# Second attention's rotary: one VectorE write doubled by ScalarE, and both token halves copied by ScalarE

**Trace summary.** One profiled execution on the slowest core, in us unless ns is written; L12 is line 12 of the kernel. 1 busy time (PEld: TensorE's weight loads), 2 busy tenths in 40 slices (PEclk: granted clock), 3 DMA queues, 4 the chain that ended last, 5 costly groups with the idle time before them and its releaser, 6 DMA issues. The chain is left out here.

```text
span 2188.0 us, 30026 instructions
## 1 busy us (share of the span) xinstructions
PE 2077.9 (95%) x10677; PEld 1752.7 (80%) x10685; DVE 1291.4 (59%) x1872; ACT 952.2 (44%) x1691; POOL 991.2 (45%) x723
## 2 busy tenths in 40 slices
PE   7999999889998999999999988889999999999997
PEld 7888877778786788888888867769998888887886
DVE  4443604867347734434379797789997864225532
ACT  4333215566224434343445654248884445444011
POOL 2333434544246688888840312210003469885344
PEclk9999999999999999999999999999999999999999
DMA  5233412353622122222244424210001111333331
GB/s 164 77 98 110 144 54 48 66 130 54 159 58 90 29 57 68 77 68 77 68 159 147 147 85 138 97 30 1 1 1 34 39 36 46 113 97 106 106 125 77
DMA packets 185892, 179.49 MB, mean 82 GB/s; under 512 B 27556, under 2 KB 147088, under 8 KB 184336
## 3 DMA queue, kind: packets, MB, share of 16 engines
q1 hardware_dynamic: 157568, 107.51, 16.9%
q10 hardware_dynamic: 19216, 46.99, 5.8%
q0 software_dynamic: 8960, 23.07, 4.8%
HBM read 150.81 MB, written 49.81 MB: 92 GB/s over the span
## 5 line engine op out<-in xcount | busy, mean ns | idle before, releaser
L1222 POOL TENSOR_SCALAR w_hi<-w_raw 128x1024 fp32r<-128x1024 f32 x67 | 76.3, 1138 | 465.6 <-issue 309.5
L1364 PE MATMUL gemm<-h_hi,w_hi 128*128 128x512 f32 x688 | 271.4, 395 | 5.5 <-POOL h_lo L1276 5.5
L1366 PE MATMUL gemm<-h_hi,w_lo 128*128 128x512 f32 x688 | 268.1, 390 | 0.0
L1365 PE MATMUL gemm<-h_lo,w_hi 128*128 128x512 f32 x688 | 267.8, 389 | 0.0
L968 POOL TENSOR_TENSOR w_lo<-wsum,w_hi 128x512 fp32r<-128x512 f32 x160 | 214.5, 1341 | 100.2 <-ACT w_hi L1841 92.1
L1841 ACT ACTIVATE w_hi<-wsum 128x512 fp32r<-128x512 f32 x171 | 108.2, 633 | 184.0 <-POOL wsum L959 97.7
L968 POOL TENSOR_TENSOR w_lo<-w_raw,w_hi 128x512 fp32r<-128x512 f32 x86 | 117.5, 1366 | 137.9 <-ACT w_hi L1841 133.5
L1225 POOL TENSOR_TENSOR w_lo<-w_raw,w_hi 128x1024 fp32r<-128x1024 f32 x67 | 166.2, 2481 | 5.6
L1446 PE MATMUL gemm<-h_hi,w_hi 128*128 128x512 f32 x416 | 162.0, 390 | 0.7 <-issue 0.7
L1448 PE MATMUL gemm<-h_hi,w_lo 128*128 128x512 f32 x416 | 161.8, 389 | 0.0
L1447 PE MATMUL gemm<-h_lo,w_hi 128*128 128x512 f32 x416 | 161.8, 389 | 0.0
(11 more groups left out here) (494 smaller groups left out, 5366.8 us busy)
## 6 DMA issues: line engine op xcount, KB each, us to landing
w_raw<-in_w_in SPq DMA_DIRECT2D x60, 512.0 KB, 4.0
down_sums<-in_ffn_w_down POOLq DMA_DIRECT2D x24, 768.0 KB, 7.2
w_raw<-in_ffn_w_gate SPq DMA_DIRECT2D x22, 512.0 KB, 4.0
w_raw<-in_ffn_w_up SPq DMA_DIRECT2D x22, 512.0 KB, 4.1
w_raw<-down_sums SPq DMA_DIRECT2D x44, 256.0 KB, 2.7
w_raw<-in_ffn_w_down SPq DMA_DIRECT2D x44, 256.0 KB, 2.9
w_raw<-in_w_out SPq DMA_DIRECT2D x16, 512.0 KB, 3.8
sig_spill<-quad ACTq DMA_DIRECT2D x5, 1024.0 KB, 3.9
```

What stands on the lines that cost most here:

```text
L1222: gp.tensor_scalar(hi[:], raw[key % 4][:], 1.0, 0.0, ALU.mult, ALU.add).then_inc(pool_hi, 1)
L1364: mm(o, hi[:, k, m], act[0][:, k, t], start=k == 0, stop=False)
L1365: mm(o, hi[:, k, m], act[1][:, k, t], start=False, stop=False)
L1366: last = mm(o, lo[:, k, m], act[0][:, k, t], start=False, stop=k == kt - 1)
```

**Starting point.**

| | us |
|---|---|
| median of 3 runs | 2189.01 (2188.05 to 2195.57) |
| profiled execution | 2190.16 |
| its span | 2188.0 |
| PE busy | 2077.9 (95%) |
| DVE busy | 1291.4 (59%) |
| ACT busy | 952.2 (44%) |
| POOL busy | 991.2 (45%) |

**Reference program.**

```python
z = jnp.einsum('bsd,de->bse', h, w_in)
q, k, v, gate_a, u_in, v_in, gate_b, g_merge = jnp.split(z, IN_SPLITS, axis=-1)
q = axial_rope(rmsnorm_2(q.reshape(B, S, N_Q_HEADS, HEAD_DIM), q_gain), row_ang, col_ang)
k = axial_rope(rmsnorm_2(k.reshape(B, S, N_KV_HEADS, HEAD_DIM), k_gain), row_ang, col_ang)
v = v.reshape(B, S, N_KV_HEADS, HEAD_DIM)
attn = block_attention(q, k, v) * jax.nn.silu(gate_a)
```

**Patch.** VectorE writes each rotated row once, into the first half of `rpd`'s pairs. A new ScalarE instruction copies that half into the second; it stands at the head of the next `q2T` on ScalarE (for the last group, at the head of its `q2B`). TensorE's `q2B` waits for this copy. ScalarE also copies the second half of the tokens out of PSUM, which VectorE did, and VectorE waits for both halves.

```diff
                 elif kind == "q2B":
-                    pe.wait_ge(N["rope_done"], (j + 1) % 5 + 1)
+                    pe.wait_ge(N["rope_twice"], (j + 1) % 5 + 1)
...
+            def rope_doubled(n):
+
+                act.wait_ge(N["rope_done"], n + 1)
+                x = rpd[:].rearrange("p c h a d -> p (c h) a d")
+                step(af(x[:, :, 1, :], x[:, :, 0, :], ACT.Copy), "rope_twice")
...
                     if kind == "q2T" and j < 4:
-                        act.wait_ge(N["rope_done"], j + 1)
+                        rope_doubled(j)
                     tokens_copied(it, 0)
                     if kind == "q2T":
-                        side_consumed(act, (it, 1))
+                        tokens_copied(it, 1)
                         if j == 4:
                             act.wait_ge(x2_out[1], 16)
                         step(af(sqs[:], tok[:], ACT.Square), "tok_sq")
...
                 elif kind == "q2B":
+                    if j == 3:
+                        rope_doubled(4)
                     if j == 4:
...
                 elif kind in tok_items:
-                    b = side_product(dve, (it, 1))
-                    if kind == "zT" and j > 0:
-                        dve.wait_ge(z_out[1], 16 * j)
-                    step.frees(v.tensor_copy(tok_dest(it, 1), b[:].rearrange("p (c n) -> p c n", c=4)), (it, 1))
-                    if kind == "q2T":
+                    if kind != "q2T":
+                        b = side_product(dve, (it, 1))
+                        if kind == "zT" and j > 0:
+                            dve.wait_ge(z_out[1], 16 * j)
+                        step.frees(v.tensor_copy(tok_dest(it, 1), b[:].rearrange("p (c n) -> p c n", c=4)), (it, 1))
+                    else:
                         side_consumed(dve, (it, 0))
+                        side_consumed(dve, (it, 1))
...
-                        one = rp1[:].rearrange("p c (h d) -> p (c h) d", d=64).unsqueeze(2).to_broadcast([P, 2 * NT, 2, 64])
-                        two = rr[:, 16:32].unsqueeze(2).unsqueeze(3).to_broadcast([P, 2 * NT, 2, 64])
-                        step(v.tensor_tensor(rpd[:].rearrange("p c h a d -> p (c h) a d"), one, two, ALU.mult), "rope_done")
+                        one = rp1[:].rearrange("p c (h d) -> p (c h) d", d=64)
+                        dst = rpd[:].rearrange("p c h a d -> p (c h) a d")[:, :, 0, :]
+                        step(v.tensor_tensor(dst, one, widen(rr[:, 16:32], 64), ALU.mult), "rope_done")
```

More of the change, by code:

```diff
@@ L727, in build_program @@
             "ln_sq", "c2_w", "c2_s", "c2_hi", "c2_lo", "idr_ready", "quad_ready",
-            "low_ready", "acc_gained", "comb_sum", "comb_add", "comb_hi", "comb_lo", "w_sum", "w_quarter_hi", "t_copied", "sg_ready", "f_made", "tok_used", "ob_sq", "ob_gained")}
+            "low_ready", "acc_gained", "comb_sum", "comb_add", "comb_hi", "comb_lo", "w_sum", "w_quarter_hi", "t_copied", "sg_ready", "f_made", "tok_used", "ob_sq", "ob_gained", "rope_twice")}
         z_out = [sem(f"z_out{i}") for i in range(2)]
```

**Estimate beforehand.** TensorE was taken as nearly always busy where the change acts, VectorE almost as full, with ScalarE becoming the path at three changes of groups. Terms 0, +2.7 and +0.3 sum to +3.0 us: 2192.0 us, range 2187.5 to 2196.0.

**Outcome.** The edit hardly moved the run time (+0.15%).

The changed kernel took 2195.76 us in the median of 20 runs, the kernel before 2189.99 us in as many; the ratio is 1.0015 with a 95% interval of 1.0008 to 1.0022, which is 3.3 us (1.8 to 4.8). The change made the kernel slower by 0.15%. The times of each kernel scatter by 8 us, and executions with a lower mean granted clock took longer: the changed kernel took 2197.4 us on average at 0.978 and 2191.2 at 0.983.

The account below looks back on a forecast made before the run.

Parts of the forecast that it names:

- ScalarE became the path at each change of groups: Next three changes of groups: ScalarE copies the new product first, then doubles; TensorE starts its transposes 1.3 us later.
- The first change of groups: Wait for the first rotated rows: hardly shrinks, shorter write plus doubling 1.22 + 1.03 against 2.29 us; counted 0.
- The next three: Next three changes of groups: TensorE starts 1.3 us later, some 0.4 us of short waits go; +0.9 each, +2.7.
- The last: Last group: doubling behind ScalarE's value copies, transposes about 2 us later, but scores wait for VectorE anyway; +0.3 us.
- the 0.4 us of short waits for VectorE: Next three changes of groups: some 0.4 us of TensorE's short waits for VectorE go away, against 1.3 us later start.
- TensorE's two long waits: First rotated rows 5.0 us, before first scores 3.5: 8.5 us, nearly all a lighter VectorE could win; gain case 2185.
- ScalarE's two copies of the tokens in a row: Next three changes of groups: both token copies follow on ScalarE at 0.60 us each, so VectorE's chain starts no earlier.
- The rival of a lower clock: New TensorE gaps lower its granted clock, about 2.5 us at each of five places, 2201.5 us; slower by over 0.5%: 0.04.

**Why the prediction was right.**

The forecast was a slowdown of 3.0 us, to 2192.0 us, within 0.5%. The measured ratio, 1.0015 (1.0008 to 1.0022), is a slowdown of 3.3 us (1.8 to 4.8). The way and the mechanism were right; that 3.0 and 3.3 lie so close is partly luck. The forecast put all of its 3.0 us into the stage that the change touches (from ScalarE's copy of query group 0's product to the first maximum of the scores), which became only 2.15 to 2.29 us longer. In absolute time the median of 2195.76 us lies just inside the forecast's range, which ended at 2196.0.

**The main cause: ScalarE became the path at each change of groups, by the order of its work.** A change of groups is what TensorE does between two products: it transposes one group to token order and the rotated rows of the group before it back. The forecast was that ScalarE would copy the new product first and double the rotated rows only then, and TensorE would start on them 1.3 us later. It waited 0.99, 1.38 and 1.38 us for them at three changes of groups, and 2.65 at the last. With nothing else changed, the doubling set ahead of the product copy took those four waits away: the stage fell from 87.84 to 84.48 us, and the kernel took 2193.02 us, where the changed kernel beside it took 2196.28; that is 0.9998 (0.9989 to 1.0007) of before. So most of the cost is the doubling's place in the order, not the doubling itself, which takes 1.06 us in an engine that was idle for 8 to 10 us ahead of each of these product copies.

**The sum's terms, against the trace.** The first change of groups was counted as 0, since half a write plus a doubling is as long as a whole write: measured −0.18 us up to the second group's transposes. TensorE's long wait there grew a little, from 4.98 to 5.25 us, and a wait of 0.43 us for VectorE behind it went away. The next three were counted as +0.9 each: measured +0.65, +0.53 and +0.78, from one change of groups to the next. The last was counted as +0.3: measured +0.37, although TensorE's wait there is 2.65 us, because other waits for VectorE shrank: the one ahead of the scores from 3.52 to 2.65 us, and one of 0.40 us within the last transposes went away. Together +2.15 in the stage (+2.29 between the second profiles of both kernels), where +3.0 was forecast. The term that was mis-sized is the 0.4 us of short waits for VectorE that the forecast set against the 1.3 at each of three changes of groups: set against the waits of 0.99, 1.38 and 1.38 us, 0.34, 0.85 and 0.60 us came back. Before, VectorE also held TensorE back inside the transposes of the rotated rows (2.16 and 2.17 us, with 1.97 after; a weight load waited 0.25 us there for VectorE's subtraction).

**VectorE's relief bought little, as forecast.** It lost 11.1 of its 76.4 us in the stage, and then stood idle for ScalarE: 3.25 us ahead of its chain at the third and fourth changes. The forecast held that TensorE's two long waits were nearly all that a lighter VectorE could win. That was too narrow: with the doubling moved ahead they stayed, at 5.25 us for the first rotated rows and 3.6 us before the scores, and the stage was still 1.21 us shorter than before, most of it (0.92 us) in the three changes of groups between them, where the short waits lay. The Trainium skill, Perfetto Trace Analysis, section "Optimizing Scalar/DVE Operations", says that moving work from a saturated VectorE to ScalarE may make sense. The trace agrees only with the order put right: the stage was 1.21 us shorter than before with the doubling moved ahead, and 2.15 longer as the change has it. Even then the whole time, 0.9998 (0.9989 to 1.0007) of before, shows no gain clear of the noise.

**The token copies.** ScalarE's two copies of the tokens in a row were forecast to leave VectorE's chain no earlier. With the second of them given back to VectorE and the doubling kept, the stage was just 0.38 us shorter (87.46 us); with both copies on ScalarE and no doubling it was 0.88 us longer than before, all at the first groups.

**The rival of a lower clock.** The forecast's way to a clear slowdown was that TensorE's new gaps lower its granted clock. They did not: over the 4 us that hold each of the four later waits the granted clock was 1.00 in both profiles of the changed kernel. Over the whole stage it was 0.97 and 0.95, against 0.96 and 0.94 before.

**What stays open.** The stage explains 2.15 to 2.29 of the 3.3 us. The rest is within the interval, but it is not the mean clock: where both kernels were timed side by side, the changed one was 3.1 to 3.6 us slower at each mean granted clock from 0.979 to 0.982 (at 0.980, 2196.4 us over three executions against 2192.8 over 19), though over only two or three of its executions each. The three other kernels that were timed with them (the doubling moved ahead, one token copy given back, the token copies alone) also came out 0.4 to 0.9 us further above the same executions of the kernel before than their stage says, each within its interval. No run shows where this lies. The stretch behind the stage, the same instructions, was longer in both profiles of the changed kernel (727.53 and 726.07 us, against 725.54 and 725.57), but most of the first of these is one place of low clock: 204 to 224 us behind the stage the granted clock was 0.91, where it was 1.00 before, and ScalarE's instructions, counted from the end of the stage, ran 0.08 us later than before ahead of it and 1.27 us later behind it. The second profile of the changed kernel has 1.00 there, so this part does not belong to the change.

**What to carry to other kernels.**

Before moving work to an idle engine, look at where in that engine's order it will stand: if it comes behind an operation that waits for the bottleneck, the idle time ahead of that wait is lost, and the bottleneck then waits for both. Here an operation of 1.06 us, run at four changes of groups, made the stage 3.4 us longer in one place of the order than in another. When two profiles differ by more than the stage that was changed, take a second profile of each kernel before explaining the rest.

**What the runs showed of the hardware that was not expected.**

The granted clock of one core differs between executions in places where the program is the same. The stretch from 667 to 679 us, ahead of the change, in the first and then in the second profile of the kernel before (columns as above, the clock is the third from the end):

```profile
667.00:679.00 12.00, 8.62 (x37) 5.81 (x36) 8.05 (x7) 4.27 (x7) 9.00 (x6) 1.00 0.67 270
```

```profile
667.00:679.00 12.00, 9.72 (x32) 6.28 (x31) 8.12 (x7) 4.26 (x7) 9.07 (x6) 0.76 0.67 267
```

Part of the stretch ran at the lower of the two levels, 1.2 GHz, in the second and not in the first. In both, TensorE had just waited 0.4 and 1.3 us for GpSimd between its matrix products; in the second the granted clock then fell to 0.50, from 673 to 680 us, and one product there took 0.63 us, where it takes 0.40 in the first. Over the whole span the mean was 0.983 and 0.979.

VectorE was slowed by GpSimd. Before the change its product of tokens and cosines took 2.48 us while GpSimd subtracted weights; with ScalarE's later copies it started only when that was all but over (0.05 us before its end), and took 1.23. Before, VectorE and GpSimd:

```profile
1426.06 2.48 DVE L2648 TENSOR_TENSOR rp<-tok,rope 128x1024 f32<-128x1024 f32 x1
```

```profile
1425.08 2.38 POOL L1225 TENSOR_TENSOR w_lo<-w_raw,w_hi 128x1024 fp32r<-128x1024 f32 x1
```

After:

```profile
1431.32 1.23 DVE L2658 TENSOR_TENSOR rp<-tok,rope 128x1024 f32<-128x1024 f32 x1 [3.25 <-ACT tok L1769]
```

```profile
1429.01 2.36 POOL L1225 TENSOR_TENSOR w_lo<-w_raw,w_hi 128x1024 fp32r<-128x1024 f32 x1
```

The overlap before is 1.40 us (1426.06 to 1427.46), the stretch 1.25. So 1.25 of the 3.25 us that VectorE stood idle were lost before too. The same holds for every such product of tokens and every write of rotated rows in the stage, in all seven profiles: the added time is the overlap less about 0.15 us, and nothing for the overlaps of 0.04 to 0.07 us. The first write of rotated rows before the change, for one, overlaps GpSimd's subtraction by 2.17 us and took 4.32 us, where the other four took 2.29. The Trainium skill, SBUF — State Buffer, section "Summary: rules for kernel authors", says that where a VectorE instruction has two SBUF inputs while a GpSimd instruction reads SBUF, the second of them to issue is blocked fully until the first finishes; the trace agrees, as nearly all of the overlap was added to VectorE's time, and VectorE was the later one each time in these rows.
